# The residual term of the mixers' norm: from TensorE products to a VectorE add in place

**Trace summary.** The page is one execution under the profiler, slowest core; times in us unless marked ns, Lnnn a source line. Parts: engine busy times, 40 slices in busy tenths (PEclk is TensorE's granted clock), DMA queues, the critical chain, the costliest instruction groups (busy, mean ns, idle before and its releaser), DMA issues. The chain is left out here.

```text
span 1842.1 us, 20231 instructions
## 1 busy us (share of the span) xinstructions
PE 1644.6 (89%) x7875; PEld 916.5 (50%) x7875; DVE 583.5 (32%) x1694; ACT 419.2 (23%) x1081; POOL 71.0 (4%) x61
## 2 busy tenths in 40 slices
PE   6897698999989899998979999988899869899996
PEld 5787574333337544333337533333688766433332
DVE  0666633111121542111123311111258563411112
ACT  1574132101012322110110210100367412211011
POOL 1001100000000000000000000000001100000000
PEclk9998899999999999999999999999999889999998
DMA  8703059999996338999989599998661225999995
GB/s 217 206 18 86 21 203 359 381 393 397 393 386 228 118 114 323 393 397 393 393 325 329 195 390 393 397 393 314 170 176 27 74 97 204 347 393 397 393 392 196
DMA packets 276572, 507.63 MB, mean 276 GB/s; under 512 B 29785, under 2 KB 98761, under 8 KB 276474
## 3 DMA queue, kind: packets, MB, share of 16 engines
q1 hardware_dynamic: 271258, 487.41, 73.2%
q0 software_dynamic: 5216, 18.88, 2.6%
HBM read 495.73 MB, written 10.52 MB: 275 GB/s over the span
## 5 line engine op out<-in xcount | busy, mean ns | idle before, releaser
L732 PE MATMUL bank<-WGU,SC 128*64 128x512 f32 x1536 | 339.2, 594 | 2.7 <-ACT SC L784 2.7
L732 PEld LDWEIGHTS bank<-WGU,SC 128*64 128x64 f32 x1536 | 107.6, 137 | 211.0 <-issue 207.5
L766 PE MATMUL bank<-WD,SC 128*64 128x512 f32 x640 | 148.6, 597 | 17.3 <-ACT SC L793 12.4
L840 DVE COPY XT<-bank 64x512 f32<-64x512 f32 x128 | 88.1, 689 | 227.7 <-PE bank L766 226.8
L789 ACT ACTIVATE SC<-bank 128x256 f32<-128x256 f32 x64 | 24.6, 384 | 476.8 <-PE bank L732 476.8
L732 PE MATMUL bank<-M,SC 128*64 128x512 f32 x512 | 120.6, 624 | 12.9 <-DMA M<-moe_w_up 12.9
L777 PE MATMUL bank<-XT,SC 128*128 128x512 f32 x256 | 117.9, 603 | 5.9 <-DVE XT L840 5.9
L834 DVE TENSOR_TENSOR SC<-SC,bank 128x256 f32<-128x256 f32 x64 | 26.6, 416 | 283.4 <-ACT SC L789 283.4
L1670 PE MATMUL bank<-XT,WGU 128*128 128x256 f32 x384 | 91.1, 396 | 11.7 <-ACT WGU L2070 11.7
L1670 PE MATMUL bank<-XT,M 128*128 128x256 f32 x384 | 87.9, 388 | 13.5 <-PEq L154 9.9
L766 PE MATMUL bank<-M,SC 128*64 128x512 f32 x384 | 89.7, 598 | 9.3 <-ACT SC L793 9.3
(11 more groups left out here) (266 smaller groups left out, 2049.9 us busy)
## 6 DMA issues: line engine op xcount, KB each, us to landing
WGU<-moe_w_gate SPq DMA_DIRECT2D x96, 1024.0 KB, 14.6
WGU<-moe_w_up SPq DMA_DIRECT2D x96, 1024.0 KB, 14.4
WD<-moe_w_down SPq DMA_DIRECT2D x40, 2048.0 KB, 17.6
M<-moe_w_down SPq DMA_DIRECT2D x24, 2048.0 KB, 18.7
M<-moe_w_gate SPq DMA_DIRECT2D x32, 1024.0 KB, 16.3
M<-moe_w_up SPq DMA_DIRECT2D x32, 1024.0 KB, 15.3
M<-a_w_in SPq DMA_DIRECT2D x24, 512.0 KB, 6.4
WGU<-a_w_in SPq DMA_DIRECT2D x24, 512.0 KB, 6.3
```

Source lines behind the costliest of these rows:

```text
L732: last = k.nc.tensor.matmul(k.bank[6][64 * c:64 * c + 64, :], self.T["XG"][:, kk, 64 * b:64 * b + 64], weights[:, kk, :, 256 * c:256 * c + ...
L766: last = k.nc.tensor.matmul(k.bank[7][64 * c:64 * c + 64, :], self.T["HT"][:, f % 2, f // 2, :], weights[:, f, 512 * c:512 * c + 512], sta ...
L840: last = self.k.nc.vector.tensor_copy(self.T["Y"][64 * b:64 * b + 64, 512 * c:512 * c + 512], self.k.bank[7][64 * c:64 * c + 64, :])
```

**Starting point.**

- time, median of 3 runs: 1843.52 us (1842.53 to 1847.83)
- the profiled execution's own time: 1843.9 us
- its span: 1842.1 us
- busy in the span: PE, PEld: 1644.6 us (89%), 916.5 us (50%)
- busy in the span: DVE, ACT: 583.5 us (32%), 419.2 us (23%)
- DMA, mean over the span: 276 GB/s

**Reference program.**

```python
for i in range(DEPTH):                                   # DEPTH = 4
    h = mixer_i(x)                                       # ends with  o @ w_out, 1024 x 1024
    x = _layer_norm(DEEPNORM_ALPHA * x + h, ln_g[i, 0], ln_b[i, 0])
    f = grouped_moe(x, router_w, router_b, moe_w_gate[i], moe_w_up[i], moe_w_down[i])
    x = _layer_norm(DEEPNORM_ALPHA * x + f, ln_g[i, 1], ln_b[i, 1])
```

**Change tried.**

`residual` is no longer called ahead of a mixer's projection, whose first product of each bank now starts the bank. In the norm, VectorE first computes X = alpha * X + bank, in place in `X`, for each half, takes the statistics from `X`, and both engines that normalise read `X` in place of the bank. The calls of `residual` in `route`, for the experts' norm, stay.

```diff
+ALPHA = (2.0 * DEPTH) ** 0.25
...
-        nc.scalar.activation(k.SC[:, t * D:t * D + HALF], k.bank[2 * t][:, :], ACT.Identity, bias=k.small[:, 12 * t:12 * t + 1],
+        nc.scalar.activation(k.SC[:, t * D:t * D + HALF], k.X[:, t, 0:HALF], ACT.Identity, bias=k.small[:, 12 * t:12 * t + 1],
...
         dve.wait_ge(s["out_done"].h, s["out_done"].at(t + 1))
-        nc.vector.bn_stats(stats[:, 0:6], k.bank[2 * t][:, :]).then_inc(chain.h, 1)
-        n[0] += 1
-        if t == 1:
-            dve.wait_ge(s["out_done"].h, s["out_done"].at(3))
-        link(nc.vector.bn_stats(stats[:, 6:12], k.bank[2 * t + 1][:, :]))
+        for h in range(2):
+            if t == 1 and h == 1:
+                dve.wait_ge(s["out_done"].h, s["out_done"].at(3))
+            half = k.X[:, t, h * HALF:(h + 1) * HALF]
+            link(nc.vector.scalar_tensor_tensor(half, half, ALPHA, k.bank[2 * t + h][:, :], ALU.mult, ALU.add))
+            link(nc.vector.bn_stats(stats[:, 6 * h:6 * h + 6], half))
...
-        nc.vector.tensor_scalar(k.SC[:, t * D + HALF:t * D + D], k.bank[2 * t + 1][:, :], mv[:, 2 * t:2 * t + 1],
+        nc.vector.tensor_scalar(k.SC[:, t * D + HALF:t * D + D], k.X[:, t, HALF:D], mv[:, 2 * t:2 * t + 1],
...
-    residual(k)
     pe.wait_ge(w_loaded.h, w_loaded.at(16))
...
-                                        WO[:, c, h * HALF:(h + 1) * HALF], start=False, stop=(c == NC - 1),
+                                        WO[:, c, h * HALF:(h + 1) * HALF], start=(c == 0), stop=(c == NC - 1),
...
             turn_z(0)
-            residual(k)
             pe.wait_ge(w_out[0].h, w_out[0].at(16))
             wait(pe, "out_copied", 2)
```

More of the change, by code:

```diff
@@ L2030, in project_out_half @@
                                                 k.M[:, 1024 * c + h * HALF:1024 * c + (h + 1) * HALF],
-                                                start=False, stop=(c == NC - 1), skip_group_check=True)
+                                                start=(c == 0), stop=(c == NC - 1), skip_group_check=True)
                     if half == 1 and (t == 1 or h == 1):
```

**Predicted.** The prediction took TensorE to set the pace where the change acts. It put 6.4 us won against 2.2 us lost, 4.2 us net, giving 1839.3 us, between 1834.5 and 1844.0.

**Outcome.** New time over old: 0.9961, so close to no change.

The changed kernel takes 1837.13 us (median of 6 runs, 1834.82 to 1843.04), the kernel before 1843.55 us (6 runs, 1841.63 to 1851.46). The ratio is 0.9961, with a 95% interval of 0.9944 to 0.9978. The profiled execution took 1835.54 us, with a span of 1833.7 us.

What follows compares the result with a forecast made beforehand.

Steps and rivals of the forecast that it cites:

- The likeliest case: Whole kernel: the change leaves the time within 0.3% of the kernel before; chance 0.65.
- 3.5 us forward, twice, and about 0.5 us back behind each: Attention and pooling: without the residual's products the projection starts 3.5 us sooner; block 1's late add costs about 0.5 us.
- In the DeltaNet nothing is lost by leaving the products out, at most 0.4 us won: DeltaNet projection: the products fill a wait for ScalarE's copies, so leaving them out gains at most 0.4 us.
- ways to the slow side: VectorE's dependent chain costs 2.5 and 1.5 us per layer and idle TensorE's granted clock falls: about 1847 us.
- VectorE's adds lengthen the wait ahead of the turn of block 0 by 1.5 us: DeltaNet norm, block 0: two VectorE adds, 1.4 us and hand-over, lengthen TensorE's 0.65 us wait by about 1.5 us.
- 1.6 us lost in each DeltaNet if TensorE alone counts: Two DeltaNets: about 1.6 us lost in each, counting TensorE alone, before any of it hides in a later wait.
- Part of that loss vanishes in the wait for the third expert's weights: After the route: TensorE's 12.9 us wait over four layers hides part of the DeltaNets' loss and of the 0.5 us.
- The sum, 4.2 us net: Whole kernel: 6.4 us won and 2.2 us lost, 4.2 us net.

**Why the prediction was right in its direction, and where its sum was off.**

The main cause of the measured gain is what the prediction began with. In attention and pooling TensorE's products of alpha times the identity stood back to back ahead of the projection, and the stage waited for nothing else. With them gone the projection begins 3.51 us sooner in each, and 3.2 and 3.3 us are left at the first routing step. With the change made in attention and pooling alone the kernel took 1833.25 us beside 1846.0 before (ratio 0.9927, 0.9915 to 0.994); with the products put back there and in the DeltaNets, their result overwritten and VectorE still adding, it took 1852.09 us (ratio 1.0023, 1.0011 to 1.0036).

The forecast was 1839.3 us from 1843.5; measured were 1837.1 from 1843.6. The likeliest case was put within 0.3%, and it came out at 0.39% (0.22 to 0.56). That interval is 4.1 to 10.3 us of gain, so the forecast 4.2 us lie at its edge, and that the gain is larger than forecast is likely but not certain. That the sum came so near is in part luck, as three of its steps failed and a term was missing.

- **3.5 us forward, twice, and about 0.5 us back behind each.** Right: 3.2 and 3.3 us are left. VectorE's add of a half took 0.69 us as forecast; 0.2 to 0.3 us of the gain were lost behind each projection, less than forecast, as TensorE's filler products (1.96 us) ran while VectorE worked.
- **In the DeltaNet nothing is lost by leaving the products out, at most 0.4 us won.** This step failed. The projection starts about 0.2 us sooner counted from the transposes, but TensorE has been idle for 3.12 us, its granted clock falls to a mean of 0.55 over the next 3.2 us, and the first 16 matmuls take 8.50 us in place of 7.03. With products put back that only keep it busy they take 7.03 us in both DeltaNets. The prediction had this among its ways to the slow side and left it out of its sum.
- **VectorE's adds lengthen the wait ahead of the turn of block 0 by 1.5 us.** Right: from 0.65 to 2.26 us.
- **1.6 us lost in each DeltaNet if TensorE alone counts.** This step failed in its size, as it left the slow matmuls out. Counted from the transposes, TensorE's last routing product ended 3.1 us later: 1.3 us by the slow matmuls (1.47 less the 0.16 us earlier start), 1.6 by the wait and 0.2 by the late add. Of these only 1.1 us were left at the first routing step in each of the two, because the block's end had waited for SyncE's load issues until 303.29 us while TensorE was done at 301.35. The two errors nearly cancel: 2.15 us lost in both together, where the forecast had 2.2.
- **Part of that loss vanishes in the wait for the third expert's weights.** This step failed, as it read the wait wrongly. The load that the end of the projection lets start goes to the first of four experts of a layer that use the tile `M`, and TensorE waits for nothing there, before or after. The 12.9 us over four layers stand at the fourth use: in layer 0 of the kernel before, the load for the first use began at 294 us and its expert at 344, and the wait, at the fourth, ended at 472. Behind the two DeltaNets that wait was 2.2 and 2.3 us before and 2.0 and 2.3 after. The stretch of routing and experts behind them did get 1.0 and 0.75 us shorter, but the matmuls behind the wait alone gained more than that, as the granted clock no longer fell there (in layer 0 a mean of 1.00 in place of 0.57, and 3.65 us in place of 5.35 for 16 matmuls). So it was in all three kernels that leave TensorE idle in the DeltaNet and in none of the four that keep it busy there; why is open.
- **The sum, 4.2 us net.** It lacked a term outside the mixers. Behind the experts of layer 2, TensorE's branch over a block that is skipped took 3.30 us before and 0.34 after, and the block 2.95 us less. In the kernel with as many instructions as before in attention and pooling, but products of 16 columns, the branch takes 3.56 us again; in all three kernels without products there it takes 0.34, though one of them came to it later than the kernel before. So the number of TensorE's instructions ahead of the branch decides it, and that was worth almost as much as one mixer. The Trainium skill, Runtime: NRT & Kernel Launch, section Instruction fetch mechanics, says that a taken branch whose target is not in the loaded window makes the sequencer fetch it by DMA before it goes on; the trace agrees in the branch's two durations, 3.3 us against 0.34, and no run here shows the fetch itself.

Against that term stand 3.2 us that the changed kernel's trace loses from the norm of layer 0 through attention, in instructions that nobody changed. All five traces in which VectorE adds in the DeltaNets lose 1.8 to 5.0 us there; the kernel before and the one that keeps its DeltaNets do not, at a mean clock of 0.97 there against 0.92 with the change in the DeltaNets alone. The kernel with the change in the DeltaNets alone took 1852.66 us beside 1846.0 (ratio 1.0041, 1.0028 to 1.0055); of the 7.4 us that its trace lost, the two ends of its DeltaNets explain 3.7, and this stretch 4.6. Why the clock falls more often there is open: it does so too in kernels that keep TensorE busy in the DeltaNet, and there is one trace of each kernel.

In the traces the mixers' ends give 4.35 us of gain, the branch 2.95 and the experts behind the DeltaNets 1.78, less these 3.19: 5.9 of the 8.5 us by which the changed kernel's trace is shorter. For the other 2.6 us no cause is shown; 1.4 of them lie ahead of the first instruction that the change touches.

**What to carry to other kernels.**

Work moved off TensorE pays where its products stand back to back on the path, and costs where they filled a wait: look for what the next product waits for, and what the engine's clock does if it stands idle there. Before and after, look at the branches and block ends that the change does not touch: here a changed number of instructions took a later branch from 3.3 to 0.34 us, and a block's end was held by an engine that only issues loads. A wait that a page sums over a kernel should be found in the timeline, with the load that ends it, before a loss is put down as hidden in it. A gain of a quarter of a per cent (4.6 us here) cannot be read from one trace, where the unchanged first 260 us differ by 2 to 3 us.

**What the runs showed of the hardware that was not expected.**

- The same branch on TensorE took 0.34 us or 3.3 to 3.6 us, by how many instructions stood 280 us and more ahead of it.
- After 3.1 us of idle time in the DeltaNet of layer 0 the changed kernel's first four matmuls began 0.85 to 0.99 us apart in place of 0.43; a mean granted clock of 0.55, between the levels of 1.2 and 2.4 GHz, is a stretch that lies almost wholly at the lower. The first 16 matmuls behind the same idle time took 8.5 to 10.1 us in the six DeltaNets of three traces, 7.03 without it.
- Behind nearly the same wait for a load, 2.19 and 2.03 us, the granted clock fell in one kernel and not in the other: 16 matmuls took 5.35 and 3.65 us.
- VectorE normalises 128 by 512 float32 in 0.54 us from `X` in SBUF and took 0.80 us from a bank, while its statistics took 0.70 us from either and ScalarE went from 0.78 to 0.81 us. VectorE's two groups, in the kernel before and after (busy us, mean ns):

```profile
L464 DVE TENSOR_SCALAR SC<-bank,small 128x512 f32<-128x512 f32 x2 | 1.6, 804 | 0.0
```

```profile
L466 DVE TENSOR_SCALAR SC<-X,small 128x512 f32<-128x512 f32 x2 | 1.1, 541 | 0.0
```

The Trainium skill, VectorE: DVE Perf Modes, section Why PSUM operands drop a tier, says that any PSUM operand holds a float32 operation to the slowest mode; the trace agrees, with 804 against 541 ns. It gained nothing here: ScalarE's half, at 0.81 us, ends last.
